# A decoder layer with 32 experts on one core: the three-way split of the tokens moved ahead of the expert selection, sums before the last norm by accumulating transposes, sample rows of that norm in four blocks of 256 channels

### What is the reference?

```python
def layer_norm(x, g, b):
    mu = mean(x); var = mean((x - mu) ** 2)                 # over the 1024 channels
    return (x - mu) * rsqrt(var + 1e-5) * g + b

def moe_ffn(x, ...):                                        # x: tokens x 1024, fp32
    logits = x @ w_router + b_router                        # 32 experts
    top_logit, top_idx = top_k(logits, 4)
    gates = softmax(top_logit)
    # every token goes to its 4 experts:
    #   g, u = split(x @ w_gate_up[e] + b_gate_up[e]); g = min(g, 7); u = clip(u, -7, 7)
    #   act = (u + 1) * g * sigmoid(1.702 * g)
    #   y[token] += gate * (act @ w_down[e] + b_down[e])

def layer_tail(x, mixed, ...):
    x = layer_norm(ALPHA * x + mixed @ w_out)               # ln1
    x = layer_norm(ALPHA * x + memory_attention(x))         # ln2
    return layer_norm(ALPHA * x + moe_ffn(x))               # ln3
```

### What was edited?

The bf16 split of the prompt rows is made before the selection: first part on GpSimd, second on ScalarE, first and last subtraction on VectorE, in a tile of its own. The sample rows are split as columns and turned once in three groups of partitions. The first gather uses the same bf16 matmuls as the others, with the turning of the gates between its fourth and fifth chunk. The chunks of the second norm are divided anew between ScalarE and VectorE. GpSimd issues the loads of the last norm's gain and bias after the logits, with eight loads of 256 channels for the sample blocks and one of a constant. The sums of the prompt rows in the last pair are turned with `is_transpose`, at other places. The 8 sample rows stand in four blocks of 32 partitions by 256 channels; their means and variances are joined by two small matmuls, and ScalarE issues four stores.

```diff
+NORM_ACT = ((0, 2, 4, 6), (0, 2, 4, 6, 7))
+NORM_DVE = ((1, 3, 5, 7), (1, 3, 5))
...
-            for tl in (lgt, posm, gat):
+            for tl in (lgt, gat, before3):
                 nc.gpsimd.memset(tl, 0.0).then_inc(s_blank, 1)
+            pool.wait_ge(s_blank, 3)
+            for k in range(3):
+                nc.gpsimd.tensor_copy(before3[0:NS, 32 * k:32 * k + NS], con("before")[0:NS, 0:NS]).then_inc(s_low, 1)
...
+            pool.wait_ge(s_sat, 4)
+            nc.gpsimd.memset(spl, 0.0).then_inc(s_blank, 1)
+            pool.wait_ge(s_dn, 56)
+            nc.gpsimd.memset(SelT, 0.0).then_inc(s_blank, 1)
+
+            pool.wait_ge(s_cols, 1)
+            nc.gpsimd.tensor_tensor(rest_s, squares_s, hi_s, ALU.subtract).then_inc(s_colr, 1)
+            pool.wait_ge(s_colr, 1)
+            pool.wait_ge(s_cols, 3)
+            nc.gpsimd.tensor_tensor(spl[:, :, 64:64 + NS], rest_s, mid_s, ALU.subtract).then_inc(s_colr, 1)
+
+            pool.wait_ge(s_mr, 4)
             for t in range(2):
-                pool.wait_ge(s_mid, t + 2)
-                nc.gpsimd.tensor_tensor(by_unit(x3[:, t, 2, :]), every_second(xh2[:, t, :]), by_unit(x3[:, t, 1, :]),
-                                        ALU.subtract).then_inc(s_x3, 1)
-            pool.wait_ge(s_x3, 4)
+                pool.wait_ge(s_xh, 3 + t)
+                nc.gpsimd.tensor_copy(by_unit(x3[:, t, 0, :]), every_second(xh2[:, t, :])).then_inc(s_hi, 1)
+
+            pool.wait_ge(s_hi, 2)
+            pool.wait_ge(s_less, 2)
+            pool.wait_ge(s_rt, 1)
             pool.dma_start(g3[:, 0, :], ln3_g.broadcast_to((P, D))).then_inc(s_g3, 16)
             pool.dma_start(g3[:, 1, :], ln3_b.broadcast_to((P, D))).then_inc(s_g3, 16)
+            for b in range(4):
+                for i, v in enumerate((ln3_g, ln3_b)):
+                    pool.dma_start(g3s[32 * b:32 * b + 32, i, :], v[:, 256 * b:256 * b + 256].broadcast_to(
+                        (32, 256))).then_inc(s_g3, 16)
+            pool.dma_start(mean_w, const[:, NCONST:NCONST + P]).then_inc(s_g3, 16)
...
-                    act.wait_ge(s_srow, 1)
-                    nc.scalar.copy(xs_rows[0:NS, :], psf[0:NS, 3072:3072 + D]).then_inc(s_srow_out, 1)
+                    act.wait_ge(s_xhs, 2)
+                    nc.scalar.copy(hi_s, squares_s).then_inc(s_cols, 1)
+                    act.wait_ge(s_cols, 1)
+                    act.wait_ge(s_blank, 4)
+                    nc.scalar.copy(spl[:, :, 0:NS], hi_s).then_inc(s_cols, 1)
+                    act.wait_ge(s_colr, 1)
+                    nc.scalar.copy(mid_s, rest_s).then_inc(s_cols, 1)
+                    act.wait_ge(s_cols, 3)
+                    nc.scalar.copy(spl[:, :, 32:32 + NS], mid_s).then_inc(s_cols, 1)
...
+                act.wait_ge(s_yo, 2)
+                for b in range(4):
+                    act.dma_start(y_sample.rearrange("b s d -> (b s) d")[:, 256 * b:256 * b + 256],
+                                  yo[32 * b + 32 - NS:32 * b + 32, 2, 0:256]).then_inc(s_yst, 16)
...
-            act.wait_ge(s_xh, 4)
             for t in range(2):
-                nc.scalar.copy(by_unit(x3[:, t, 0, :]), every_second(xh2[:, t, :])).then_inc(s_hi, 1)
+                act.wait_ge(s_less, t + 1)
+                nc.scalar.copy(x3[:, t, 1, :], rest[:, t, :]).then_inc(s_mid, 1)
+            act.wait_ge(s_srow, 1)
             act.wait_ge(s_xz, 1)
-            act.wait_ge(s_srow_out, 1)
-            nc.scalar.copy(by_unit(xs3[0:NS, :]), every_second(xs_rows[0:NS, :])).then_inc(s_hi, 1)
+            nc.scalar.copy(by_unit(xs3[0:64 + NS, :]), every_second(psf[0:64 + NS, 3072:3072 + D])).then_inc(s_xs3, 1)
             act.wait_ge(s_rt_out, 2)
             nc.scalar.activation(rex, rex, ACT.Exp).then_inc(s_gex, 1)
-            act.wait_ge(s_rt, 1)
             act.wait_ge(s_xs, 2)
             nc.scalar.activation(xT, xT, ACT.Copy, scale=ALPHA).then_inc(s_alpha, 1)
...
+            def rest_of(t):
+
+                dve.wait_ge(s_hi, t + 1)
+                nc.vector.tensor_tensor(by_unit(rest[:, t, :]), every_second(xh2[:, t, :]), by_unit(x3[:, t, 0, :]),
+                                        ALU.subtract).then_inc(s_less, 1)
+
+            def low_of(t):
+
+                dve.wait_ge(s_mid, t + 1)
+                nc.vector.tensor_tensor(x3[:, t, 2, :], rest[:, t, :], x3[:, t, 1, :], ALU.subtract).then_inc(s_least, 1)
...
-                for c in range(1, DC, 2):
+                    sample_logits()
+                for i, c in enumerate(NORM_DVE[k]):
+                    if k == 1 and i == 2:
+                        rest_of(0)
...
+            def shifted(i, t, x, gain):
+
+                nc.vector.scalar_tensor_tensor(x, psf[:, 512 * LASTB[t]:512 * LASTB[t] + x.shape[1]],
+                                               mean_of if t == 2 else mv[:, t, 0:1], gain, ALU.subtract,
+                                               ALU.mult).then_inc(s_g3d, 1)
+
+            def normed(i, t, x, shift):
+
+                scale_of(2, i, t, False)
+                dve.wait_ge(s_g3d, i)
+                nc.vector.scalar_tensor_tensor(x, x, rstd[:, t, 1:2], shift, ALU.mult, ALU.add).then_inc(s_yo, 1)
+
             def last_layer_norm():
 
-                dve.wait_ge(s_g3, 32)
-                for i, t in enumerate(LORDER):
-                    n = TCH[t][1]
-                    stats_of(2, i, t, LASTB[t])
-                    if i:
-                        nc.vector.scalar_tensor_tensor(
-                            yo[0:n, t, :], psf[0:n, 512 * LASTB[t]:512 * LASTB[t] + D], mv[0:n, t, 0:1],
-                            g3[0:n, 0, :], ALU.subtract, ALU.mult).then_inc(s_g3d, 1)
-                    scale_of(2, i, t, i == 0)
-                    if i:
-                        dve.wait_ge(s_g3d, i)
-                        nc.vector.scalar_tensor_tensor(yo[0:n, t, :], yo[0:n, t, :], rstd[0:n, t, 1:2],
-                                                       g3[0:n, 1, :], ALU.mult, ALU.add).then_inc(s_yo, 1)
+                dve.wait_ge(s_g3, 16 * 11)
+                first, second, _ = LORDER
+                stats_of(2, 0, first, LASTB[first])
+                scale_of(2, 0, first, True)
+                stats_of(2, 1, second, LASTB[second])
+                dve.wait_ge(s_ln, 9)
+                link(nc.vector.bn_stats(stats[:, 2, 0:6], ps[:, LASTB[2], 0:256]))
+                nc.vector.bn_aggr(mv[:, 2, :], stats[:, 2, 0:6]).then_inc(s_blocks, 1)
+                shifted(1, second, yo[:, second, :], g3[:, 0, :])
+                dve.wait_ge(s_joined, 1)
+                link(nc.vector.tensor_copy(mean_of, ps[:, 1, 0:1]))
+                link(nc.vector.tensor_tensor(off_mean, mv[:, 2, 0:1], mean_of, ALU.subtract))
+                nc.vector.scalar_tensor_tensor(mv[:, 2, 1:2], off_mean, off_mean, mv[:, 2, 1:2], ALU.mult,
+                                               ALU.add).then_inc(s_blocks, 1)
+                normed(1, second, yo[:, second, :], g3[:, 1, :])
+                dve.wait_ge(s_joined, 2)
+                nc.vector.tensor_scalar(rstd[:, 2, 0:1], ps[:, 1, 9:10], EPS, None, ALU.add).then_inc(s_var, 1)
+                shifted(2, 2, yo[:, 2, 0:256], g3s[:, 0, :])
+                normed(2, 2, yo[:, 2, 0:256], g3s[:, 1, :])
...
+            rest_of(1)
+            low_of(0)
...
+            low_of(1)
             dve.wait_ge(s_rt_out, 1)
             dve.wait_ge(s_rt, 2)
-            own[0] += 2
-            nc.vector.scalar_tensor_tensor(posm[:, 0:2, :], ps[:, 1, 128:192].rearrange("p (t e) -> p t e", t=2),
-                                           1.0, msk[:, 0:2, :], ALU.add, ALU.mult).then_inc(dve_own, 1)
-            nc.vector.scalar_tensor_tensor(posm[0:NS, 2:3, :], ps[0:NS, 1, 192:224].unsqueeze(1), 1.0,
-                                           msk[0:NS, 2:3, :], ALU.add, ALU.mult).then_inc(dve_own, 1)
-            dve.wait_ge(dve_own, own[0])
+            link(nc.vector.scalar_tensor_tensor(posm, ps[:, 1, 128:224].rearrange("p (t e) -> p t e", t=3), 1.0, msk,
+                                                ALU.add, ALU.mult))
...
-            dve.wait_ge(e_gx, 2)
-            for t in range(2):
-                dve.wait_ge(s_hi, t + 1)
-                x = every_second(xh2[:, t, :])
-                nc.vector.tensor_tensor(x, x, by_unit(x3[:, t, 0, :]), ALU.subtract).then_inc(s_less, 1)
-            dve.wait_ge(s_mid, 1)
-            nc.vector.tensor_copy(xs3[32:32 + NS, :], mid_s[0:NS, :]).then_inc(s_x3, 1)
-            nc.vector.tensor_tensor(xs3[64:64 + NS, :], rest_s[0:NS, :], mid_s[0:NS, :], ALU.subtract).then_inc(
...
+            def sample_rows():
+
+                pe.wait_ge(s_cols, 4)
+                pe.wait_ge(s_colr, 2)
+                for c in (4, 5, 6, 7, 0, 1, 2, 3):
+                    if c == 0:
+                        pe.wait_ge(s_rts_out, 3)
+                    ins = tp(psf[0:64 + NS, 3072 + P * c:3072 + P * c + P], spl[:, c, 0:64 + NS], ident)
+                ins.then_inc(s_srow, 1)
...
```

(128 more changed lines are left out.)

105 lines of the change are left out of this document (43 added, 62 removed).

### Where does the old version spend its time?

How to read it: one execution, slowest core, us unless ns; L and a number is a source line. 1 busy time by engine, 2 the same in 40 slices (tenths; PEclk the granted TensorE clock), 3 DMA queues, 4 the chain that set the end, 5 groups by cost and what they waited for, 6 DMA issues and landing times.

```text
span 1260.7 us, 16576 instructions
## 1 busy us (share of the span) xinstructions
PE 1200.6 (95%) x6579; PEld 568.4 (45%) x6579; DVE 370.9 (29%) x913; ACT 236.3 (19%) x442; POOL 43.4 (3%) x68
## 2 busy tenths in 40 slices
PE   9999999999999999999989999898989899989996
PEld 8994477877443433433333333233333333333332
DVE  4756734634422130212202130302021221202133
ACT  4543321223210201102020201010110102020101
POOL 2201000100200000000000000000000000000001
PEclk9999999999999999999999999999999999999999
DMA  9995995999599999999999999999999999999993
GB/s 328 253 319 179 291 356 218 377 345 410 192 426 427 425 430 427 426 428 426 430 428 427 427 426 431 427 426 428 426 431 427 427 427 427 429 427 426 427 425 161
DMA packets 62708, 485.11 MB, mean 385 GB/s; under 512 B 6240, under 2 KB 6596, under 8 KB 34416
## 3 DMA queue, kind: packets, MB, share of 16 engines
q1 hardware_dynamic: 58576, 469.36, 91.4%
q0 software_dynamic: 3936, 15.15, 3.7%
q10 hardware_dynamic: 160, 0.10, 0.0%
HBM read 479.42 MB, written 5.17 MB: 384 GB/s over the span
## 4 chain that ended last, share of the span: by engine, by line
PE 66%; DMA 30%; DVE 2%; ACT 1%; issue 0%; SPq 0%; POOL 0%; DVEq 0%; POOLq 0%
PE ps L2165 28%; DMA late<-in_w_gate_up_dram 16%; DMA ring<-in_w_gate_up_dram 14%; PE ps L1702 11%; PE ps L2223 6%; PE ps L2205 6%; PE ps L1739 5%; PE ps L1883 1%; PE ps L2124 1%; PE ps L2135 1%; PE ps L2231 1%; PE ps L1905 1%; PE ps L2049 1%; DVE arena L1318 1%; PE ps L2072 1%; PE ps L2192 1%
## 5 line engine op out<-in xcount | busy, mean ns | idle before, releaser
L2165 PE MATMUL ps<-ring,arena 128*64 128x512 f32 x1536 | 360.4, 601 | 13.3 <-DMA ring<-in_w_gate_up_dram 13.3
L1601 DVE TENSOR_TENSOR arena<-arena,ps 128x264 f32<-128x264 f32 x128 | 55.2, 431 | 569.5 <-PE ps L2223 569.4
L2165 PEld LDWEIGHTS ps<-ring,arena 128*64 128x64 f32 x1536 | 99.8, 136 | 197.9 <-issue 163.6
L2205 PE MATMUL ps<-ring,arena 128*64 128x512 f32 x768 | 171.6, 595 | 14.1 <-DMA ring<-in_w_down_dram 14.1
L1035 ACT ACTIVATE arena<-arena 128x512 f32<-128x512 f32 x32 | 20.2, 632 | 466.8 <-DVE arena L1584 466.8
L2205 PEld LDWEIGHTS ps<-ring,arena 128*64 128x64 f32 x768 | 53.7, 137 | 118.8 <-issue 104.0
L2223 PE MATMUL ps<-arena 128*128 128x264 f32 x256 | 91.2, 438 | 0.0
L2165 PE MATMUL ps<-late,arena 128*64 128x512 f32 x384 | 90.0, 596 | 0.0
L1702 PE MATMUL ps<-arena,ring 128*128 128x256 f32 x384 | 88.1, 380 | 0.0
L2223 PEld LDWEIGHTS ps<-arena 128*128 128x128 f32 x256 | 38.1, 188 | 103.8 <-issue 103.8
L1702 PEld LDWEIGHTS ps<-arena,ring 128*128 128x128 f32 x384 | 70.8, 189 | 10.9 <-issue 1.8
(11 more groups left out here) (307 smaller groups left out, 972.7 us busy)
## 6 DMA issues: line engine op xcount, KB each, us to landing
ring<-in_w_gate_up_dram SPq DMA_DIRECT2D x96, 2048.0 KB, 34.1
ring<-in_w_down_dram SPq DMA_DIRECT2D x48, 2048.0 KB, 34.4
late<-in_w_gate_up_dram SPq DMA_DIRECT2D x16, 2048.0 KB, 33.8
arena<-in_w_gate_up_dram SPq DMA_DIRECT2D x16, 1024.0 KB, 31.9
late<-in_w_gate_up_dram SPq DMA_DIRECT2D x16, 1024.0 KB, 34.1
late<-in_w_down_dram SPq DMA_DIRECT2D x8, 2048.0 KB, 35.3
ring<-in_w_in_dram SPq DMA_DIRECT2D x11, 1024.0 KB, 19.8
ring<-in_cache_mem_k_dram SPq DMA_DIRECT2D x8, 1024.0 KB, 6.9
```

The costliest lines, as they stand in the source:

```text
L1601: nc.vector.tensor_tensor(xT[:, c, :], xT[:, c, :], ps[:, 2 + c % 2, 0:T], ALU.add).then_inc(e_y_out, 1)
L2165: ins = mm(ps[64 * j:64 * j + 64, 6 * a + gu, :], x, w[:, D * gu + 512 * j:D * gu + 512 * j + 512], start=(c < 0), stop=(c == 7), skip_gro ...
L2205: ins = mm(ps[64 * j:64 * j + 64, 4 + half, :], x, w[:, kk, 512 * half:512 * half + 512], start=(m == 0), stop=(m == 7), skip_group_check= ...
```

### What were the times without the change?

| what | value |
|---|---|
| median of 3 runs | 1263.25 us |
| the profiled execution: its own time / span in the trace | 1262.47 us / 1260.7 us |
| TensorE busy | 1200.6 us (95%) |
| DMA moved over the span | 485 MB, mean 385 GB/s |
| chain of waits: TensorE / DMA | 66% / 30% of the span |
| DMA from 320 to 330 us | 0 GB/s |
| DMA from 350 to 400 us | 426 GB/s, share 1.01 |
| DMA from 1240 us to 1245 us | 0 GB/s |
| granted TensorE clock, mean | 0.998 |
| loads of the last norm's gain and bias | 2 of 512 KB, issued between 325 and 350 us, 9.6 and 15.2 us to landing |

### What did the forecast say?

The prediction took the weight stream to bound the kernel from about 330 to about 1238 us. Its terms, 4.0 + 2.1 + 2.6 + 0.8 = 9.5 us, gave 1253.7 us, range 1251.3 to 1257.0.

### What happened to the run time?

Run time stayed within half a per cent, down by 0.32%.

The changed kernel takes 1259.32 us (median of 6 runs, 1258.01 to 1260.26) against 1263.33 us: a ratio of 0.9968, 95% interval 0.9958 to 0.9978. The forecast was 1253.7 us, with a range from 1251.3 to 1257.0; the kernel is faster, by 4.0 us and not by 9.5.

The account below looks back on a forecast made before the run.

Parts of the forecast that it names:

- The first gather in bf16: Experts' start: gather and gate transposes shrink from 9.2 to about 4.0 us, so experts and refill start 4.0 us sooner.
- one subtraction on VectorE: Ahead of the positions before the first gather: a subtraction of about 1.2 us, of which only half is hidden.
- The loads of gain and bias moved out of the stream into the idle stretch: Two 512 KB loads move to where DMA idles before the experts: 2.4 us at 427 GB/s, 2.1 counted.
- Accumulating transposes and a filled wait: Last pair: sixteen sums become transposes, 1.9 us less, and a 0.68 us wait before the last down projection is filled; 2.6 us.
- the last weights land about 2.4 us before their use: Last pair of experts: the last weights were to arrive just early enough for the 2.6 us saving.
- The sample rows' last norm in four blocks of 256 channels: Kernel's end: passes of 1.27 us shrink to a quarter width, against added small operations and four stores; 0.8 us gained.

### Why the kernel is 4.0 us faster and not 9.5

The main cause of the gain: from the start of the experts to about 1235 us the kernel is bound by its weight stream, and the change starts that stream sooner and takes 1 MB of loads, the last norm's gain and bias, out of it. In the traces the refill, the first reload of a slot of the weight ring, comes 1.9 us sooner (328.01 against 329.93), and the stretch from there to a load that arrives near 1130 us is 1.7 us shorter (800.9 against 802.6). With these loads, and nine small new ones, put back into the stream the kernel took 1261.83 us in place of 1259.32, and the same stretch was 803.6 us. What is missing from 9.5 us lies in three places of about equal size: the tail grew by 1.6 us where 0.8 was to be gained, the refill came 1.9 us sooner in the traces and not 4.0, and the last pair gave 0.9 and not 2.6. Step by step:

**The first gather in bf16, forecast at 4.0 us at the refill: right in mechanism, half of it lost to causes not forecast.** The forecast's own terms, 5.2 us of shorter gather less 0.6 and 0.8 of delay, make 3.8 and not 4.0. The gather did shrink from 9.2 to 5.1 us. The forecast let it start 0.6 us late because of one subtraction on VectorE; it started 2.2 us late. 0.8 of that is the late start of the norm in this trace and about 0.3 the subtraction. The other 1.1 is TensorE's clock, granted at half for some 3 us behind the logits: six filler matmuls took 4.5 us in place of 2.8, and the matmuls that count the experts' positions wait behind them. From the norm's first statistics to the first matmul of the experts it was 24.8 us before the change, 22.1 us in the profiled execution after it, with half clock, and 21.0 us in that of the kernel that had only the old norm of the sample rows put back and kept the full clock: 3.8 us gained with the clock, 2.7 without. What TensorE did before the clock fell: in the norm's waits, from 302 to 307 us, the changed kernel runs four matmul instructions of 512 columns where there were six, and has transposes of the sample rows in place of the last two. Neither the waits nor the missing matmuls are the reason by themselves: with the waits closed by three fillers of 256 columns, which put more plain matmul back than the change had removed, the kernel took 1259.02 us and its profiled execution lost the clock again. Nor do the transposes decide it alone: the profiled execution with the old norm of the sample rows ran the same matmuls up to the fillers with the same waits (0.60 and 0.33 us) and kept the full clock, as did the one with the counts read early. No run took the transposes out. The fall is not in every execution: taking a mean clock of 0.996 or less as its sign, it is in 17 of 39 executions of the changed kernel and its variants, and in 3 of 29 of the kernel before. In the changed kernel itself the two such executions took 1260.1 and 1260.3 us, the other four 1258.0 to 1259.6. Another 0.8 us, at the end of the gather, is TensorE's reading of two counts of expert pairs into registers, which the longer gather had covered. With the counts read in the middle of the gather the wait showed ahead of the turning of the gates instead, and only 0.2 us came back.

**The loads of gain and bias moved out of the stream into the idle stretch, forecast at 2.1 us: right.** It is 1.7 us by the traces.

**Accumulating transposes and a filled wait, 2.6 us in the last pair: the step that failed is "the last weights land about 2.4 us before their use".** The forecast was 2.6 us, from sixteen accumulating transposes in place of plain sums and one wait of TensorE filled with them. The transposes were as cheap as forecast, but from the last `w_gate_up` arrival (1191.44 us before, 1188.36 after) to the end of the last down projection only 0.9 us was gained. TensorE caught up with the stream and waited 2.5 us for weights (1.35 + 0.63 + 0.51). I had taken the landing for the moment at which DMA traffic stops. The view of stretches of the changed kernel shows the difference, for traffic stops near 1235.1 us,

```profile
1234.00:1236.00 2.00, 2.00 (x12) 0.58 (x8) 0.00 (x0) 0.00 (x0) 0.00 (x0) 1.00 0.56 238
1236.00:1238.00 2.00, 1.49 (x10) 0.71 (x10) 0.00 (x0) 0.00 (x0) 0.00 (x0) 1.00 0.02 8
```

while the chain has the last load landed at 1203.08 + 34.30 = 1237.4 us. Traffic before ended near 1238.6 us. There the last load was issued as the second of two, at 1206.15 us, and took 34.7 us to land (timeline, where the row merges the two issues, then the view of the DMA issues from 1205 to 1208 us):

```profile
1201.13 5.35 SPq L652 DMA_DIRECT2D ring<-in_w_down_dram  x2
```

```profile
ring<-in_w_down_dram SPq DMA_DIRECT2D x1, 2048.0 KB, 34.7
```

So it landed at 1240.8 to 1240.9 us, and the second half of the last down projection needed it at about 1241.4, which is 3.7 us ahead of the projection's end as in the changed kernel. The margin was 0.6 us and not 2.4, and the changed kernel used it up. The rest of the 0.9 us is no gain of TensorE: the last load came 49.0 us behind the `w_gate_up` arrival named above and not 49.4, as that arrival was itself late. The Trainium skill, "DMA: Bandwidth & Descriptors", section "Anatomy of one DMA — SWDGE (gpsimd) path", puts, for loads issued by GpSimd, about 2 us between issue and completion that are not data movement, most of it the receipt; the 2.3 us here, on SyncE's queue, are near it. The step needed the landing and not the traffic.

**The sample rows' last norm in four blocks of 256 channels, forecast to gain 0.8 us at the end: wrong in sign.** The stretch from the last down projection to the end grew from 15.6 to 17.2 us. The forecast counted VectorE's passes; the sample rows do finish 0.5 us sooner. What ends the kernel now is not they but the two 512 KB stores of the prompt rows: tile 0's last pass stands behind the small operations that join the means, and its store goes out 2.7 us later relative to the down projection; tile 1's waits behind it in the same queue. One of those operations, on a single column, took 2.01 us beside a GpSimd pass of 2.00 us. Splitting the four small stores of the sample rows over two queues changed nothing in the one execution there is (5.41 us from tile 0's store to the end, 5.43 with four on one). With the old norm of the sample rows put back the kernel took 1258.26 us and the stretch 16.3 us. So 0.9 of the 1.6 us are shown to come from the new norm; the other 0.7 stayed, since the one small store at the end took 3.1 us where it had taken 2.3, and why is open. With tile 0's pass moved ahead of the joining it took 1259.13 us and 16.6 us, since that pass then ran beside GpSimd and took 3.06 us.

**The account between the traces:** 1.9 (refill) + 1.7 (loads) + 0.9 (last pair) - 1.6 (tail) = 2.9 us, less 0.6 us by which the next arrival after the one near 1130 us was late: it came 59.5 us behind that one in place of 58.9. It did so in four of the six traces of changed kernels whose chain shows this wait, and I have no cause for it; about 0.4 of the 0.6 is what came back inside the last pair's 0.9. That is the 2.4 us between the traces; the norm's late start, 0.8 us, is inside the first term. The profiled executions lie 0.8 us above their median after the change and 0.9 us below it before, and with that it is 4.0 us.

Open: why the granted clock falls in some executions and not in others, and what filler would hold it. A kernel with the full 512-column matmuls back beside the transposes was not tried, nor one without the transposes.

### What carries over to other kernels?

In a kernel bound by its load stream, ask of each saving whether it lets the stream start sooner or carry less; savings on the consumer near the end count only up to the gap between a load's landing (issue plus issue-to-landing, never the moment when traffic stops) and its use. In a tail, look for the transfer that ends last and put the work that releases it first; a small operation ahead of it costs what its engine must wait for, not its own length. When a long operation is shortened, look at what it hid: register reads and another engine's work.

### What did the runs show of the hardware?

- A VectorE operation on one column with two SBUF operands (0.16 us) took 2.01 us when it fell on a 2.0 us GpSimd pass with two tensor inputs, or, in four other traces, the next one did (1.84 us in place of 0.22); a 128x1024 pass took 3.06 us in place of 1.28. The Trainium skill, "GPSIMD Engine Reference", section "1. Specifications", names this sharing for Vector instructions with two SBUF inputs; the traces agree. The delay was about the same for both sizes, 1.85 us for the one column and 1.78 us for the 1024. In the kernel before the Vector pass had started 0.5 us ahead of GpSimd's; there it took 1.52 us and GpSimd's 2.85.
- The granted clock stood at one of two levels, 1.00 and 0.50 (2.4 and 1.2 GHz; other values are stretches that hold both). It fell to the lower at about 313 us for some 3 us, though TensorE had been busy without a break since 308.4 us (since 305.1 us in the run with three fillers); its waits lay before. Two other profiled executions, with the same matmuls up to there and the same waits of 0.60 and 0.33 us, kept 1.00.
- A transpose of 128x128 fp32 that accumulates onto PSUM took 0.16 us, the same sum as a plain matmul with the identity 0.27 us.
- The last data of the last weight load moved about 2.3 us before the load counted as landed (1235.1 against 1237.4 us).
